# Order of four pieces of work within a head of the gated DeltaNet mixer, and the queue that stores its states

**Profiler page.** The page is one execution under the profiler, slowest core; times in us unless marked ns, Lnnn a source line. Parts: engine busy times, 40 slices in busy tenths (PEclk is TensorE's granted clock), DMA queues, the critical chain, the costliest instruction groups (busy, mean ns, idle before and its releaser), DMA issues.

```text
span 2525.8 us, 45078 instructions
## 1 busy us (share of the span) xinstructions
PE 2202.3 (87%) x17758; PEld 2009.7 (80%) x17758; DVE 1189.6 (47%) x1476; ACT 924.3 (37%) x1179; POOL 888.5 (35%) x389
## 2 busy tenths in 40 slices
PE   5999879888888669999999699596999999999992
PEld 3999867777777669999999699595788778877881
DVE  5000055555554142111121503416888788887886
ACT  3000134444444121100110200003777777777773
POOL 3656122333333526655564266422111121112111
PEclk8999789999999889999999899896999999999996
DMA  6334233333331112222222122215999999999995
GB/s 230 109 126 168 71 118 117 126 123 110 113 124 45 56 33 83 77 65 67 83 79 62 35 83 66 78 47 187 349 353 363 362 348 355 369 363 348 356 364 227
DMA packets 293495, 431.90 MB, mean 171 GB/s; under 512 B 15825, under 2 KB 192074, under 8 KB 293322
## 3 DMA queue, kind: packets, MB, share of 16 engines
q1 hardware_dynamic: 264682, 380.28, 43.4%
q10 hardware_dynamic: 25104, 36.96, 4.3%
q0 software_dynamic: 3600, 13.11, 1.4%
HBM read 406.11 MB, written 27.85 MB: 172 GB/s over the span
## 4 chain that ended last, share of the span: by engine, by line
PE 72%; DVE 9%; issue 8%; ACT 5%; POOL 4%; DMA 1%; DVEq 0%; SPq 0%; POOLq 0%; ACTq 0%
PE psum L695 37%; PE psum L1076 13%; PE psum L1095 7%; PE psum L841 6%; POOL m_lo L459 2%; DVE cy L1733 1%; PE psum L715 1%; ACT m_hi L1534 1%; PE psum L1135 1%; PE psum L816 1%; ACT ojunk L1269 1%; DVE hp L1611 1%; PE psum L1042 1%; DVE qf L1733 1%; DVE a_lo L1618 1%
## 5 line engine op out<-in xcount | busy, mean ns | idle before, releaser
L459 DVE TENSOR_TENSOR m_lo<-m_raw,m_hi 128x2048 fp32r<-128x2048 f32 (+2 forms) x240 | 532.1, 2250 | 114.1 <-ACT m_hi L1534 112.9
L1534 ACT ACTIVATE m_hi<-m_raw 128x2048 fp32r<-128x2048 f32 (+1 forms) x254 | 444.0, 1769 | 63.9 <-PE psum L1076 46.5
L695 PE MATMUL psum<-a_hi,w_hi 128*128 128x320 f32 x1728 | 402.4, 315 | 60.9 <-DVE a_lo L1618 29.1
L517 POOL TENSOR_TENSOR w_hi<-raw,zero 128x2048 fp32r<-128x2048 f32 (+2 forms) x68 | 248.7, 3657 | 509.4 <-PE psum L695 397.7
L695 PE MATMUL psum<-a_lo,w_hi 128*128 128x320 f32 x1728 | 399.0, 313 | 0.0
L695 PE MATMUL psum<-a_hi,w_lo 128*128 128x320 f32 x1728 | 398.5, 312 | 0.0
L695 PEld LDWEIGHTS psum<-a_hi,w_hi 128*128 128x128 f32 x1728 | 292.0, 191 | 69.7 <-issue 38.8
L520 POOL TENSOR_TENSOR w_lo<-raw,w_hi 128x2048 fp32r<-128x2048 f32 (+2 forms) x68 | 329.4, 4844 | 5.3
L695 PEld LDWEIGHTS psum<-a_hi,w_lo 128*128 128x128 f32 x1728 | 293.2, 191 | 0.0
L695 PEld LDWEIGHTS psum<-a_lo,w_hi 128*128 128x128 f32 x1728 | 293.1, 191 | 0.0
L459 POOL TENSOR_TENSOR m_lo<-m_raw,m_hi 128x2048 fp32r<-128x2048 f32 x14 | 63.9, 4567 | 580.3 <-ACT m_hi L1534 580.3
(11 more groups left out here) (330 smaller groups left out, 3319.6 us busy)
## 6 DMA issues: line engine op xcount, KB each, us to landing
m_raw<-in_moe_w_dram SPq DMA_DIRECT2D x376, 512.0 KB, 6.2
m_raw<-in_moe_w_dram SPq DMA_DIRECT2D x112, 384.0 KB, 5.4
raw<-in_mod_w_dram SPq DMA_DIRECT2D x40, 1024.0 KB, 5.6
raw<-in_ffn_w_dram SPq DMA_DIRECT2D x44, 512.0 KB, 4.9
raw<-in_dn_w_in_dram SPq DMA_DIRECT2D x32, 512.0 KB, 4.7
raw<-in_sc_w_in_dram SPq DMA_DIRECT2D x24, 512.0 KB, 4.2
projected<-stage ACTq DMA_DIRECT2D x16, 640.0 KB, 3.1
mod_raw<-in_mod_w_dram SPq DMA_DIRECT2D x8, 1024.0 KB, 13.3
```

Source lines behind the costliest of these rows:

```text
L459: eng.tensor_tensor(m_lo[q][:, 0:n], m_raw[s][:, 0:n], m_hi[q][:, 0:n].bitcast(F32), ALU.subtract)\
L517: pool.tensor_tensor(w_hi[s][:, 0:cols], raw[s][:, 0:cols], zero[:, :].broadcast_to([P, cols]), ALU.add)\
L695: mm = pe.matmul(psum[:, 4 * s + 2 * m + a, 0:HALF], w[:, k, m, :], v[:, k, a * HALF:(a + 1) * HALF], start=(k == 0 and n == 0), stop=(k = ...
L1534: act.activation(m_hi[q][:, 0:n], m_raw[s][:, 0:n], ACT.Copy).then_inc(sem("m_high"), 1)
```

**Old kernel.**

- median of three runs: 2528.44 us
- the profiled execution's own time: 2527.64 us
- its span in the profile: 2525.8 us
- busy: TensorE, VectorE, ScalarE, GpSimd: 87%, 47%, 37%, 35%
- granted TensorE clock, mean over the span: 0.934
- 400 to 500 us of the span: TensorE, VectorE, ScalarE busy; granted clock: 86.7%, 54.4%, 38.2%; 0.95
- 600 to 700 us of the span: the same: 90.0%, 58.3%, 44.0%; 0.95

**Task.**

```python
proj = x @ w_in
qkv  = silu(dwconv_centred(proj[..., :3072], conv_w))     # three taps
q, k = l2norm(...), l2norm(...)                           # 8 heads x 128
g    = -exp(a_log) * softplus(ab[:, :, 0:2] + dt_bias)    # both directions
beta = sigmoid(ab[:, :, 2:4])

# per head and direction, chunks in sequence
gc    = cumsum(g)
decay = exp(gc_i - gc_j)  (lower triangle)
lmat  = strict_lower(einsum(k * beta, k) * decay)
u, w  = triangular_solve(lmat + I, [v * beta, k * beta * exp(gc)])
intra = lower(einsum(q, k) * decay)
def step(state, ...):
    v_new = u - w @ state
    o     = (q * exp(g)) @ state + intra @ v_new
    state = state * exp(g_last) + (k * exp(g_last - g)).T @ v_new

o = rmsnorm(o_f + reverse(o_b), norm_w) * silu(z)
y = o.reshape(b, n, 1024) @ w_out                          # the final context states are outputs too
```

**Change tried.** Four pieces of work are put elsewhere in the streams, and none is added or removed. On ScalarE the exponentials of the second direction (`decays(a, 1)`) stand ahead of the scan's step 2 (`scan_u(i, 2)`), and the squares of the finished head's output and the gate's Silu (`o_squares`, `z_gate`) stand ahead of the Silu of the queries (`silu(a, 2)`). On VectorE the state of step 0 (`scan_s(i, 0)`) stands ahead of the convolution of the queries (`conv_of(a, 2)`). The two stores of a head's context state go from ScalarE's queue to SyncE's, ahead of the load of the fourth late slice of an iteration; those of the last head stand ahead of the loads of the output projection.

```diff
@@ block.sync
+            def state_out(h):
+                for d, dst in enumerate((new_fwd, new_bwd)):
+                    sp.wait_ge(sem(f"sup{d}"), 4 * h + 1)
+                    sp.dma_start(dst[0, 0, h], sp0[:, d, :]).then_inc(sem("st_out"), 16)
+
             sp.wait_ge(sem("split"), U_DN_OUT)
             for q in range(MOD_LATE):
+                if q % LATE_PER_HEAD == 3 and q >= LATE_PER_HEAD:
+                    state_out(q // LATE_PER_HEAD - 1)
                 n, c0 = (0, MOD_FIRST * 512 + 256 * q) if q < 16 else (1, 256 * (q - 16))
                 if q >= 2:
                     sp.wait_ge(sem("mod_used"), 2 * MOD_FIRST + q - 1)
...
+            state_out(H - 1)
             pairs(2, lambda i, s: square_unit(dn_w_out[0], i * 2 + s, s), "split", U_DN_OUT,
                   ("mod_used", 2 * MOD_FIRST + MOD_LATE))
...
+            sp.wait_ge(sem("st_out"), 32 * H)
             sp.wait_ge(sem("y_out"), 16 * TT)
@@ block.scalar, heads()
-                    if h:
-                        state_out(i)
                     if more:
                         mod_part(a, 1)
                         silu(a, 1)
                     if h:
                         scan_u(i, 0)
                     if more:
                         mod_part(a, 2)
+                    if f >= 0:
+                        o_squares(f)
+                        z_gate(f)
+                    if more:
                         silu(a, 2)
                     if a + 1 < H:
                         fetch(a + 1)
-                    if f >= 0:
-                        o_squares(f)
-                        z_gate(f)
                     if more:
                         key_norm(a)
...
                         keys(a)
                         decays(a, 0)
                         mod_part(a, 4)
+                        decays(a, 1)
                     if h:
                         scan_u(i, 2)
-                    if more:
-                        decays(a, 1)
                     if f >= 0:
                         o_high(f)
@@ block.vector, heads()
                     if more:
                         key_columns(a)
                         grams(a)
+                    if h:
+                        scan_s(i, 0)
+                    if more:
                         conv_of(a, 2)
                     if h:
-                        scan_s(i, 0)
                         scan_o(i, 0)
```

More of the change, by code:

```diff
@@ L1336, in scan_u @@
                         .then_inc(sem(f"oq{d}"), 1)
[L1338 to L1341, removed]
             def mod_part(a, i):
```

**Outcome.** The edit saved 1.2% of the run time.

The changed kernel takes 2496.85 us, the median of four runs (2491.93 to 2498.33), against 2526.35 us before (also four runs; the 2528.44 us above are the median of three of them): 29.5 us less, ratio 0.9877 with a 95% interval of 0.9864 to 0.9889. The profiled execution took 2498.1 us, its span is 2496.3 us, the mean granted clock 0.936.

The account below looks back on a forecast made before the run. It took no engine as full in the heads, each iteration being one chain hopping between engines. Terms: 22.4 + 5 - 1.8 = 25.6 us less, or 2502.8 us; predicted 2503 us, between 2492 and 2515 us.

Parts of the forecast that it names:

- The exponentials bring 3.2 us an iteration: In the heads, exponentials of the second direction moved ahead let `of` end earlier: 3.2 us in each of seven iterations, 22.4 us.
- They can follow their matmul: On ScalarE, the second direction's exponentials run from about 461.7 to 463.1 us, their decay matmul having ended at 461.64.
- Squares and gate in the gap bring 0.85 us an iteration: Squares and gate fill ScalarE's 1.90 us idle time before the queries' Silu: 0.85 us in six iterations, 5 us.
- the forecast's other terms: Besides the exponentials: 5 us gained in six iterations, some 1.8 us lost in the one without a finished head.
- The early state costs: On VectorE the state waits for TensorE's products to 448.13 us, so the convolution starts near 448.6, not 446.73 us.
- The state of the third step would end last as before, 2541 us: Strongest way to slower: scan's third state on VectorE ends last, no 22.4 us gain, 1.8 us delay seven times; slower 0.04.
- The stores cost nothing: The stores find their states ready; their new queue costs nothing that ends last.
- the iteration that has no finished head: First of seven iterations: 3.2 us gained by the exponentials, some 1.8 us lost by the later convolution.

**Why the prediction was right.**

The forecast was 25.6 us less, 2503 us, in a range of 2492 to 2515 us; the medians differ by 29.5 us, to 2496.85 us. The main cause of the gain is the one it named: ScalarE works in order, and the exponentials of the second direction stood behind a copy of the scan whose input came some 4 us later than theirs. With these exponentials moved alone the kernel takes 2505.39 us against 2526.66 us, a ratio of 0.9927 (0.9905 to 0.9949), and every iteration with a finished head is 3.0 us shorter between the start of the values and that of the gate product (12.54 or 12.55 against 15.57 us or more).

Three instructions of VectorE mark an iteration here: the copy of a head's context state, the product that makes the next head's values (`vt`), and the gate product (`of`), which applies the gate to the finished head's output. Seven iterations scan one head and prepare the next; the first of them has no finished head yet.

- *The exponentials bring 3.2 us an iteration.* Measured 3.03 us on the mean of six iterations with the whole change. The forecast allowed for slower products beside GpSimd, and they came: VectorE's four products of Gram matrix and decay for both directions take 3.53 us in one stretch, where the two pairs had taken 1.94 us beside GpSimd and 1.00 us with GpSimd idle.
- *They can follow their matmul.* They start 0.03 us behind it; before, they started 4.89 us behind it.
- *Squares and gate in the gap bring 0.85 us an iteration, as the convolution starts 1.9 us later for the early state.* Measured, from the copy of the context state to the values: 0.86 us in iterations whose clock is full up to there (15.43 against 14.57 us), 0.78 us on the mean of six. With the exponentials put back alone the changed kernel took 2522.62 us, 4.0 us less than before; the forecast's other terms add up to 3.2 us.
- *The early state costs.* Right: with it put back behind the convolution the changed kernel takes 2487.07 us, about 10 us less. The changed kernel would be better without that part. What the early state takes back depends on squares and gate: with these late and the state early the kernel took 2529.86 us, with both late 2505.39 us.
- *The state of the third step would end last as before, 2541 us.* It did not, nor had it before: in the iteration read, the state starts right behind the gate product in both kernels, and TensorE's products that it needs ended before that product began (469.66 against 470.74 us before, 465.08 against 465.30 us now). These products stood behind transposes that waited 2.29 us for the late exponentials, and come earlier with them.
- *The stores cost nothing.* So it was in the one iteration that isolates them: it takes 53.94 us with the stores on either queue.

The term that was mis-sized is the iteration that has no finished head. The forecast took 3.2 us of gain and 1.8 us of loss there, 1.4 us in all; measured were 5.92 us (61.23 to 55.31 us). The six others give 24.42 us, of which 22.86 us lie where the change acts, and the forecast's 3.2 and 0.85 us make 24.3 us. What was overlooked is TensorE's clock. The iteration without a finished head from copy to copy, in the kernel before, in the changed kernel and with the exponentials alone moved (start and end, length, then busy time and instructions of TensorE, weight load, VectorE, ScalarE and GpSimd; granted clock, DMA share, GB/s):

```profile
378.69:439.92 61.23, 54.96 (x933) 47.43 (x932) 32.91 (x81) 24.70 (x58) 18.36 (x19) 0.92 0.36 113
382.82:438.13 55.31, 51.02 (x933) 44.27 (x933) 33.59 (x82) 23.76 (x58) 18.64 (x19) 1.00 0.38 126
378.68:432.62 53.94, 50.74 (x933) 44.20 (x932) 33.49 (x82) 24.35 (x58) 18.64 (x19) 1.00 0.40 129
```

The same 933 matmuls keep TensorE busy for 54.96 us before and for 51.02 us in the changed kernel: 3.94 of the 5.92 us are the same matmuls taking less time, at a mean granted clock of 1.00 instead of 0.92, and 1.98 us are idle time saved, to be set against the forecast's 1.4 us. So the forecast's own terms measured 18.18 + 4.68 + 1.98 = 24.84 us against 25.6 us. The rest of the 29.5 us of the profiled spans it had put at nothing: these 3.94 us, 1.56 us in the six iterations between `of` and the next copy, less 0.84 us outside the heads.

Stretches of 4 us of that iteration in the kernel before, in the same columns:

```profile
404.00:408.00 4.00, 1.32 (x34) 1.09 (x34) 3.20 (x8) 0.61 (x3) 2.06 (x3) 1.00 0.02 4
408.00:412.00 4.00, 3.09 (x55) 2.79 (x53) 2.66 (x10) 0.44 (x1) 2.75 (x4) 0.61 0.00 0
412.00:416.00 4.00, 4.00 (x51) 3.66 (x50) 0.26 (x1) 1.69 (x5) 1.24 (x2) 0.53 0.02 4
```

and with the exponentials alone moved, where the iteration begins at the same time (378.68 against 378.69 us):

```profile
404.00:408.00 4.00, 3.48 (x86) 3.02 (x84) 3.20 (x11) 0.44 (x1) 2.75 (x4) 1.00 0.02 4
408.00:412.00 4.00, 4.00 (x98) 3.74 (x94) 1.65 (x4) 1.58 (x5) 1.23 (x2) 1.00 0.02 4
412.00:416.00 4.00, 4.00 (x122) 3.79 (x122) 2.07 (x6) 0.87 (x2) 1.68 (x2) 1.00 0.13 36
```

Before, TensorE waited 0.60 us for the exponentials and 2.08 us for products of VectorE that follow them, and was busy for 1.32 of 4 us; the granted clock was 0.61 and 0.53 in the next two stretches, most of the time at the lower of its two levels (1.2 GHz). Without the waits it is busy for 3.48 us and the clock stays at 1.00. With the exponentials alone moved the iteration fell from 61.23 to 53.94 us, 7.3 us for a wait whose removal is worth 3.0 us in the others: TensorE's idle time fell by 3.07 us (6.27 to 3.20 us), and its busy time, for the same matmuls, by 4.22 us (54.96 to 50.74 us). In the profiles of all six kernels the clock of this iteration goes with the exponentials: 0.92 and 0.94 in the two that have them late (61.23 and 61.24 us), 1.00 in the four that have them early (53.94 to 55.31 us). The clock was not changed by itself in any run. The Trainium skill ("TensorE: Matmul & The Clock Gate", "HAM oscillation — how this bites in real kernels") describes a kernel in which TensorE waits long for each load, is put back to the lower clock and starts its next work slow. The stretches above agree in that the clock was low behind the waits, 0.61 and 0.53, but here no wait in front of them was longer than 2.08 us.

Outside the heads the changed kernel lost 4.13 us ahead of the first copy of the context state. No part of the change acts there, and kernels that share that code reached the copy between 376.96 and 385.44 us. It is a spread of single profiles.

**What to carry to other kernels.**

In an engine that works in order, compare for each instruction when its own inputs were ready with when it started; where they lie microseconds apart, move it ahead of what stands in front of it; the worth is the part of that distance that the next engine can use. Moving work into an idle gap pays in full only if the gap's end stays where it was: here the early state pushed the convolution, the gap's end, later and took back 1.15 of the 2.01 us that the filled gap was worth in an iteration (15.43 us to the values before, 13.42 without the early state, 14.57 with it). Where several moves go into one change, take each out once: here three of four moves together took 2487.07 us and all four 2496.85 us. When a wait of TensorE is removed, look also at the granted clock of the stretch behind it.

**What the runs showed of the hardware.**

- A wait of TensorE could cost more than its length. In the changed kernel with squares and gate put back behind the queries' Silu, an idle time of 2.86 us was followed by two stretches of 4 us at a granted clock of 0.50, and 2.07 us for matmuls that take 1.13 us at full clock. From 420 us to the end of the heads' pipelined iterations the mean clock of that kernel was 0.91 (to 807 us); with the exponentials alone moved it was 0.99 (to 778 us), in the kernel before 0.96 (to 805 us). Not every wait did so: in one iteration of the kernel before TensorE waited 2.3 us and 2.1 us for the exponentials and the gate product and the clock was 1.00 from 440 to 500 us.
- The products of Gram matrix and decay, 64 x 320 with both inputs in SBUF, took VectorE 1.00 us for two with GpSimd idle (from 468.04 us in the kernel before) and 1.94 us for two while GpSimd multiplied the keys (from 462.47 us).
